# A further root phase amid the last chunk of a recurrent-attention step: scans spread from slot 37 to slot 46, sample columns set in groups, output products begun with their high passes

## The diff under test

A root phase is added at slot 36 (tiles 29 to 32); the one of slot 40 then has tiles 33 to 36. Scans are dealt out by a table: two each in slots 37 to 40, then one a slot in 41, 42, 44, 45 and 46. Slots 37, 38 and 39 get 1, 1 and 2 scans more than before, and the gate stage holds seven scans where it held eleven. The sample columns of decay and input are set by VectorE once for a group of tiles (1, 4 and 3 tiles), and ScalarE sets the root's column to 1 behind the root. The low splits of four output weights (it was two) are left until the last y value. The output stage takes the first half of product O0, then only the high-weight passes of the first half of O1 and O2, then the rest.

```diff
-SPLITS_WAIT = O0 - 2
+SPLITS_WAIT = O0 - 4
...
+MIDWAY = BASE + KT // 2
+LAST_SCANS = {0: 2, 5: 2, 6: 2, 7: 2, 8: 2, 9: 1, 10: 1, 11: 0, 12: 1, 13: 1, 14: 1}
...
 def root_tiles(s):
     if s == WAKE + LAG:
         return list(range(TILES - LAG, TILES))
+    if s == MIDWAY:
+        return list(range(BASE - LAG, s - LAG))
+    if s == WAKE:
+        return list(range(MIDWAY - LAG, s - LAG))
     if s % KT or not 0 < s <= WAKE:
         return []
     return list(range(max(0, s - KT - LAG), s - LAG))
...
 def scan_tiles(s):
-    if s == WAKE + LAG + 1:
-        return list(range(TILES - LAG, TILES))
     m = s % KT
-    if s < KT or s > WAKE + LAG:
+    if s < KT or s > BASE + max(LAST_SCANS):
         return []
+    if s >= BASE:
+        first = BASE - KT - LAG + sum(LAST_SCANS.get(i, 1) for i in range(s - BASE))
+        return list(range(first, first + LAST_SCANS.get(s - BASE, 1)))
     tiles = root_tiles(s - m)
-    if s >= WAKE:
-        return tiles[2 * m:2 * m + 2]
     return tiles[0:2] if m == 0 else tiles[m + 1:m + 2]
...
             def lru_roots(run):
-                for t in run:
-                    if t % KT in (0, KT - LAG):
-                        resets(t)
+                for first, end in GROUPS:
+                    if first in run:
+                        resets(first, end)
                 act.wait_ge(decay_done.sem, decay_done.at(run[-1] + 1))
                 part = TR[:, run[0] % KT:run[-1] % KT + 1, 0:flat(run[0])]
-                nc.scalar.activation(part, part, ACT.Sqrt, scale=0.25).then_inc(root_th.sem, len(run))
+                ins = nc.scalar.activation(part, part, ACT.Sqrt, scale=0.25)
+                if run[0] >= BASE:
+                    link(ins)
+                    at = part[:, :, SAMPLE_AT - 1]
+                    ins = nc.scalar.activation(at, at, ACT.Copy, scale=0.0, bias=1.0)
+                ins.then_inc(root_th.sem, len(run))
...
-                for run in runs[:1]:
+                for run in runs if m else runs[:1]:
                     lru_roots(run)
...
                 if t >= BASE:
-                    dve.wait_ge(damped.sem, damped.at(t + 1))
-                    v.memset(aa[:, SAMPLE_AT - 1:SAMPLE_AT], 0.0)
-                    link(v.tensor_copy(ti[:, SAMPLE_AT - 1:SAMPLE_AT], HST[:, n:n + 1]))
+                    dve.wait_ge(sample_set.sem, sample_set.at(sample_group(t)))
...
+            def sample_states(n0, n1):
+                dve.wait_ge(damped.sem, damped.at(BASE + n1))
+                dve.wait_ge(state_in.sem, state_in.at(2))
+                v.memset(AA[:, n0:n1, SAMPLE_AT - 1], 0.0)
+                v.tensor_copy(TI[:, n0:n1, SAMPLE_AT - 1], HST[:, n0:n1]).then_inc(sample_set.sem, 1)
...
                     if 0 <= t < TILES:
                         damp_input(t)
+                    for first, end in SAMPLE_GROUPS:
+                        if t == end - 1:
+                            sample_states(first - BASE, end - BASE)
                     for u in ripe:
                         scan(u)
...
+            def high_passes(p, k1):
+                j, row = weights_of(p - BASE)
+                of = operands(p)
+                pe.wait_ge(w_hi.sem, w_hi.at(j + 1))
+                if BEFORE[p] is not None:
+                    pe.wait_ge(proj_free.sem, proj_free.at(BEFORE[p] + 1))
+                for k in range(k1):
+                    for n, x in enumerate(of(k)):
+                        nc.tensor.matmul(bank(p), w_part(j, 0)[:, row + k, :], x, start=(k == 0 and n == 0), stop=False)
+
+            def low_passes(p, k1):
+                j, row = weights_of(p - BASE)
+                of = operands(p)
+                sem, n = lo_split(j)
+                pe.wait_ge(sem.sem, sem.at(n))
+                for k in range(k1):
+                    nc.tensor.matmul(bank(p), w_part(j, 1)[:, row + k, :], of(k)[0], start=False, stop=False)
...
-                    if m == 0:
-                        together(p, RING_BANKS, *((in_order("y0"), KT // 2) if kind == "O" else (in_order("y1"),)))
+                    if c == O0:
+                        half = KT // 2
+                        project(p, in_order("y0"), 0, half)
+                        for i in range(1, RING_BANKS):
+                            high_passes(p + i, half)
+                        project(p, in_order("y0"), half)
+                        for i in range(1, RING_BANKS):
+                            low_passes(p + i, half)
+                            project(p + i, None, half)
+                    elif m == 0:
+                        together(p, RING_BANKS, in_order("y1"))
```

More of the change, by code:

```diff
@@ L232 @@
 assert [t for s in range(KT * (LAST + 2)) for t in scan_tiles(s)] == list(range(TILES))
+GROUPS = []
+for _s in range(KT * (LAST + 2)):
+    for _t in root_tiles(_s):
+        if GROUPS and _t != root_tiles(_s)[0] and _t // KT == GROUPS[-1][0] // KT:
+            GROUPS[-1][1] = _t + 1
+        else:
+            GROUPS.append([_t, _t + 1])
+SAMPLE_GROUPS = [group for group in GROUPS if group[0] >= BASE]
 def resets_in(t):
@@ L240, in resets_to, with sample_group @@
 def resets_to(t):
-    return sum(len(resets_in(u)) for u in range(t + 1) if u % KT in (0, KT - LAG))
+    return sum(len(resets_in(first)) for first, _ in GROUPS if first <= t)
+def sample_group(t):
+    return sum(first <= t for first, _ in SAMPLE_GROUPS)
 UNITS = NKV * OWN_BLOCKS
@@ L488, in build @@
         gate_scaled = stage("gate_scaled")
-        root_th, reset_done = stage("root_th"), stage("reset_done")
+        root_th, reset_done, sample_set = stage("root_th"), stage("reset_done"), stage("sample_set")
         b_done, lru_done = stage("b_done"), stage("lru_done")
@@ L614, in input_term @@
                 pool.wait_ge(damped.sem, damped.at(t + 1))
+                if t >= BASE:
+                    pool.wait_ge(sample_set.sem, sample_set.at(sample_group(t)))
                 nc.gpsimd.tensor_tensor(ti, ti, tr, ALU.mult).then_inc(b_done.sem, 1)
@@ L816, in decays, with resets @@
                 nc.scalar.activation(aa, r, ACT.Exp, scale=C1[:, 0, n:n + 1], bias=C1[:, 0, n:n + 1]).then_inc(decay_done.sem, 1)
-            def resets(t):
+            def resets(t, end):
                 n = t % KT
-                to = KT - LAG if n == 0 else KT
                 if resets_in(t):
-                    act.wait_ge(damped.sem, damped.at(t - n + to))
+                    act.wait_ge(damped.sem, damped.at(end))
                 for i in resets_in(t):
-                    at = AA[:, n:to, RESETS[i][1]]
+                    at = AA[:, n:n + end - t, RESETS[i][1]]
                     nc.scalar.activation(at, at, ACT.Copy, scale=VEC[:, V_RESET + i:V_RESET + i + 1]).then_inc(reset_done.sem, 1)
             def lru_roots(run):
-                for t in run:
-                    if t % KT in (0, KT - LAG):
-                        resets(t)
+                for first, end in GROUPS:
+                    if first in run:
+                        resets(first, end)
                 act.wait_ge(decay_done.sem, decay_done.at(run[-1] + 1))
                 part = TR[:, run[0] % KT:run[-1] % KT + 1, 0:flat(run[0])]
-                nc.scalar.activation(part, part, ACT.Sqrt, scale=0.25).then_inc(root_th.sem, len(run))
+                ins = nc.scalar.activation(part, part, ACT.Sqrt, scale=0.25)
[4 more added lines that the diff above has]
+                ins.then_inc(root_th.sem, len(run))
             def gate_tanh(c, i, o=None):
@@ L1314, in _ @@
                         split_low(j)
[L1315 to L1318, removed]
             silu_first(KT - 1)
@@ L1323, in _ @@
                     split_low(j)
+            dve.wait_ge(lru_done.sem, lru_done.at(TILES))
+            v.tensor_copy(HSO[:], TI[:, :, FLAT - 1])
+            v.tensor_copy(HC[:], TI[:, :, PROMPT - 1]).then_inc(states_done.sem, 1)
             for c in range(O0, NPROD):
```

## What the kernel has to compute

```python
def _rg_lru(xc, h0, wr, br, wi, bi, lam):
    xf = xc.astype(jnp.float32)
    r = jax.nn.sigmoid(_block_diag(xf, wr, br))
    i = jax.nn.sigmoid(_block_diag(xf, wi, bi))
    log_a = -LRU_C * r * jax.nn.softplus(-lam)
    a = jnp.exp(log_a)
    b = jnp.sqrt(-jnp.expm1(2.0 * log_a)) * (i * xf)
    b = b.at[:, 0].add(a[:, 0] * h0)
    _, h = lax.associative_scan(combine, (a, b), axis=1)   # h[t] = a[t] * h[t-1] + b[t]
    return h, h[:, -1]

def _mixer_a(u, h0, conv_prev, w_in, cw, cb, wr, br, wi, bi, lam, w_out):
    xg = u @ w_in
    xb, gate = xg[..., :D_RNN], xg[..., D_RNN:]
    xc, conv_new = _causal_conv(xb, conv_prev, cw, cb)
    h, h_last = _rg_lru(xc, h0, wr, br, wi, bi, lam)
    y = (h * jax.nn.silu(gate)) @ w_out
    return y, h_last, conv_new
```

## The kernel as it stood

| what | value |
| --- | --- |
| time, median of 3 runs | 545.36 us (545.07 to 545.88) |
| profiled execution: time, span of the slowest core | 545.0 us, 543.2 us |
| spans of the other cores | 528.6 to 543.0 us |
| TensorE matmul busy | 510.4 us (94%) |
| VectorE, ScalarE, GpSimd busy | 427.7, 372.3, 269.8 us |
| last chunk (slots 32 to 39), about | 218 to 260 us of the span |
| gate stage (slots 40 to 47), about | 260 to 303 us of the span |
| output products begin | 303.3 us |

### Its profile

One profiled execution on the slowest core, in us unless ns is written; L12 is line 12 of the kernel. 1 busy time (PEld: TensorE's weight loads), 2 busy tenths in 40 slices (PEclk: granted clock), 3 DMA queues, 4 the chain that ended last, 5 costly groups with the idle time before them and its releaser, 6 DMA issues.

```text
span 543.2 us, 8622 instructions; the slowest of 8 cores (528.6 to 543.2 us)
## 1 busy us (share of the span) xinstructions
PE 510.4 (94%) x3083; PEld 486.4 (90%) x3083; DVE 427.7 (79%) x672; ACT 372.3 (69%) x667; POOL 269.8 (50%) x223
## 2 busy tenths in 40 slices
PE   7689999999999999999988999999999998889993
PEld 6479888999999999999977999999999986789992
DVE  3278999989999999999689777595566889469642
ACT  4467898899888988978983456465355567458441
POOL 0056535644873474469866524433043536736431
PEclk9889999999999999999998999999999999999997
DMA  2498462130234000232332174343346422247104
GB/s 103 164 289 118 42 42 38 34 62 19 30 31 49 11 1 1 78 116 78 116 101 95 40 222 170 129 132 101 135 136 196 140 74 79 79 134 234 40 1 78
DMA packets 22225, 50.83 MB, mean 94 GB/s; under 512 B 4136, under 2 KB 12072, under 8 KB 22056
## 3 DMA queue, kind: packets, MB, share of 16 engines
q1 hardware_dynamic: 22184, 50.30, 35.0%
HBM read 48.67 MB, written 1.62 MB: 93 GB/s over the span
## 4 chain that ended last, share of the span: by engine, by line
PE 33%; DVE 32%; ACT 16%; issue 9%; SPq 3%; POOL 3%; DMA 3%; ACTq 0%; POOLq 0%; DVEq 0%
PE psum L1446 30%; DVE conv_out L1087 9%; DVE root_then_scan L1121 5%; DVE operand_a L1053 3%; DMA w_ri_raw<-w_ri 3%; DVE w_split L1064 3%; DVE psum L1098 2%; DVE psum L1070 2%; SPq L529 2%; SPq L525 2%; ACT root_then_scan L835 2%; ACT decay L816 2%; ACT conv_out L798 1%; ACT L806 1%; ACT psum L806 1%
## 5 line engine op out<-in xcount | busy, mean ns | idle before, releaser
L1446 PE MATMUL psum<-operand_a,w_split 128*128 128x420 f32 (+4 forms) x1392 | 263.3, 343 | 13.5 <-DVE gate_tanh L1145 4.5
L1446 PEld LDWEIGHTS psum<-operand_a,w_split 128*128 128x128 f32 x1392 | 244.8, 190 | 23.7 <-DVE operand_a L1053 7.9
L1446 PE MATMUL psum<-operand_b_hi,w_split 128*128 128x260 f32 (+2 forms) x576 | 123.8, 304 | 2.0 <-issue 0.9
L608 POOL TENSOR_TENSOR square_sum<-square_sum,square 128x420 f32<-128x420 f32 (+3 forms) x55 | 61.5, 1118 | 83.9 <-ACT square L766 82.6
L1446 PEld LDWEIGHTS psum<-operand_b_hi,w_split 128*128 128x128 f32 x576 | 95.6, 188 | 4.4 <-issue 3.9
L1446 PE MATMUL psum<-operand_b_lo,w_split 128*128 128x260 f32 (+2 forms) x288 | 86.8, 301 | 0.0
L1087 DVE SCALAR_TENSOR_TENSOR conv_out<-psum,vec,conv_out 128x416 f32<-128x416 f32 (+1 forms) x120 | 76.3, 636 | 9.9 <-ACT conv_out L798 8.2
L1064 DVE TENSOR_TENSOR w_split<-w_raw,w_split 128x1024 fp32r<-128x1024 f32 x53 | 77.3, 1461 | 1.9 <-ACT w_split L752 1.9
L752 ACT ACTIVATE w_split<-w_raw 128x1024 fp32r<-128x1024 f32 x68 | 71.2, 1049 | 7.8 <-DMA w_raw<-w_big 7.7
L622 POOL TENSOR_TENSOR conv_lo<-conv_out,conv_hi 128x416 fp32r<-128x416 f32 (+1 forms) x40 | 44.2, 1105 | 63.3 <-ACT conv_hi L758 63.0
L615 POOL TENSOR_TENSOR input_then_h<-input_then_h,root_then_scan 128x416 f32<-128x416 f32 (+1 forms) x40 | 52.7, 1330 | 17.8 <-ACT root_then_scan L835 17.8
(11 more groups left out here) (167 smaller groups left out, 762.6 us busy)
## 6 DMA issues: line engine op xcount, KB each, us to landing
w_raw<-w_big SPq DMA_DIRECT2D x68, 512.0 KB, 3.7
x_then_resid<-x SPq DMA_DIRECT2D x24, 210.0 KB, 5.8
w_pairs_raw<-w_pairs SPq DMA_DIRECT2D x8, 256.0 KB, 3.3
x_then_resid<-x SPq DMA_DIRECT2D x8, 208.0 KB, 12.2
x_then_resid<-x SPq DMA_DIRECT2D x8, 194.0 KB, 4.6
y_out<-x_then_resid SPq DMA_DIRECT2D x4, 260.0 KB
w_ri_raw<-w_ri SPq DMA_DIRECT2D x1, 1024.0 KB, 13.8
p_raw<-p SPq DMA_DIRECT2D x1, 388.0 KB, 7.1
```

The lines of the kernel that those rows point to most:

```text
L608: nc.gpsimd.tensor_tensor(ACC[:, 0:w], ACC[:, 0:w], SQ[:, k % 2, 0:w], ALU.add).then_inc(added[o].sem, 1)
L1446: ins = nc.tensor.matmul(bank(p), w_part(j, part)[:, row + k, :], x, start=(k == 0 and n == 0), stop=(k == nk - 1 and n == 2))
```

## Measured

New time over old: 1.0072, so slower.

The changed kernel is slower: the ratio of its times to those of the kernel before is 1.0072 (95% interval 1.0047 to 1.0096), which on 545.4 us is 3.9 us (2.6 to 5.2). Only executions in which no group of cores ran at a visibly lower clock are compared: 13 of 20 of the changed kernel, with a median of 549.7 us, and 19 of 20 of the kernel before, with 545.4.

A forecast was written before the change was run, and what follows sets the result against it. VectorE was taken to hold TensorE in the gate stage: 6.5 us won there less 3 us of new last-chunk stalls, about 3.3 us off, gave 542.1 us, range 539.0 to 546.0 (faster 0.68, same 0.13, slower 0.19).

The forecast's parts named there:

- TensorE's waits and the lower clock there: Gate stage: TensorE waits 1.89, 2.32 and 0.95 us, clock 0.66 after the first; about 6.5 us, nearly all waits ended.
- the high passes first: Output stage: they only spare a wait for the late low splits and are worth nothing by themselves.
- the 3 us of new stalls in the last chunk: Slots 37 to 42: TensorE stalls an estimated 3 us because of moved scans, input terms and the root phase.
- 7 to 9 us behind: Last chunk: VectorE falls some 7 to 9 us behind under the moved scans and added root phase.
- three-slot lag: Last chunk: TensorE has slack through running three slots behind; new stalls estimated at only 3 us.
- Moved scans: Gate stage to last chunk: four scans of about 1.65 us, 6.6 us landing on nearly full VectorE and GpSimd.
- small savings: Ahead of the last y value: some small column writes leave VectorE, besides 9.7 us of scans and low splits.
- priced by its loads: Last chunk: the added root phase brings two more table loads, 2.56 us, that hold up the next tile's tanh.
- The other side named by the prediction: Last chunk: saturated GpSimd and VectorE stall TensorE 9 us, gate stage returns only 6.5, giving 548 us; slower had 0.19.

## Review

### Why the prediction was wrong

- **Main cause.** The change is slower because the root phase added at slot 36 (roots of four tiles between two table loads) stops ScalarE's tanh of the next tile, and with it VectorE for 4.4 us, inside a chunk where VectorE was busy 4.90 of 5 us. VectorE does not make this up, and TensorE waits for what hangs on VectorE's last taps. With that phase and every scan in its old slot, the stretch from the last chunk's start to the output products took 89.6 us, without the phase 86.0: 3.6 us (3.2 where only cores with the same clock at the end of the gate stage are compared) of the 4.95 by which the change lengthens this stretch (85.6 to 90.55 us). With the phase's square roots replaced by copies, so that no function table is loaded there, the changed kernel's stretch was 3.0 us shorter. The Trainium skill, ScalarE: Activation LUTs, section "Table sets: the hidden batching unit", counts sqrt behind exp as a switch of tables and advises to batch by set; the trace agrees on the switch, with two loads for each added phase. The Trainium skill, ScalarE: Activation LUTs, section "What ACT_TABLE_LOAD costs", puts a switch at a load of about 1283 ns and a drain of about 1380 ns; the trace agrees on the load, 1.28 us, but without both loads the phase took ScalarE 2.36 us instead of 5.18, 1.41 us for each switch, and the measurement decides.
- **The second cause** is the two scans in slot 39. With that slot free of scans, the stretch was 2.65 us shorter. VectorE ends the last convolution taps late, ScalarE stands 3.61 us for them at slot 40, and in its fixed order two roots, a table load and the tanh of tile 37 wait behind. With only the instruction that waits, the high part of the last convolution tile, moved behind the decay, the stretch was 2.0 us shorter and TensorE's wait 3.67 us instead of 5.59.
- **Right: what the gate stage holds.** The prediction put TensorE's waits and the lower clock there at 6.5 us, and had the moved scans end them. The stage fell from 31.5 to 24.9 us, 6.6 us, on the profiled cores. It was the scans that did it: with them put back, waits of 2.01, 1.61 and 2.04 us returned, though two of the four low splits and most column writes had left VectorE's order there. Right too: what follows the output products' start was unchanged. The prediction held the high passes first to be worth nothing; with the grouped columns and late splits, but without the phase and the moved scans, the stretch was 86.0 us against 85.6. The high passes were not run alone.
- **Wrong: the step that failed is the 3 us of new stalls in the last chunk.** They were 11.8 us: the matmuls behind the last gate products came that much later after the chunk's start. TensorE waited 10.5 us in five waits, where it had waited 0.66, and the rest is matmuls that took longer. The prediction had VectorE fall 7 to 9 us behind and set most of this off against slack of TensorE "through its three-slot lag". VectorE's last taps came 13.6 us later in the stretch (58.0 instead of 44.4 us behind the reciprocal), and at the last tile there was no slack: the kernel before already waited 0.66 us there. At tile 35 there was some, as its low part had been ready 3.0 us ahead of its matmul; with the phase it came 5.0 us later, and TensorE waited 1.95. But slack at the earlier tiles saves nothing when the last gate products wait all the same.
- **Why VectorE's lag was 13.6 us and not 7 to 9.** Moved scans were priced at 1.65 us each, 6.6 us in all. In slots 37 and 38 the price was about right (3.38 us for two scans instead of 1.65 for one); in slot 39 the sample columns and the two scans took 0.67, 1.92 and 3.11 us, 5.7 us by themselves. The column write of a group, counted among small savings, was no saving there: in slot 39 without scans it took 2.38 us. The phase was priced by its loads, 2.56 us; it costs VectorE 4.4 us, since VectorE needs the tanh at the head of each slot and ScalarE had only 0.8 us in 5 free. This showed when the column writes were moved behind the scan of slot 35: the scan was 2.05 us shorter and VectorE's wait for the tanh 2.19 us longer.
- **The other side named by the prediction**, that the last chunk stalls TensorE by the whole moved work and the gate stage gives back only 6.5 us, was right in its sum and only in part in its cause. It put the stalls at 9 us, and they were 11.8. It blamed full VectorE and GpSimd, where the largest part came from ScalarE's phase; the three waits that end with GpSimd, 2.95 us in all, lie ahead of the last wait, which sets the end: in two kernels with and without the first two of them the gate products ended equally long, 6.8 us, behind VectorE's last taps.
- **What stays open.** The parts do not add up as single costs, since each run moves what the others wait for: root phase 3.6 us, then the scans of slots 37 and 38 win 1.7, then those of slot 39 cost 2.65, and the rest 0.4. A kernel that keeps the phase and the scans of slots 37 and 38, but has neither the scans in slot 39 nor ScalarE's old order there, was not run.

### What to carry to other kernels

Work moved out of a stage that waits has to be priced where it lands: look at the busy shares of every engine there, and at the last product of the stage, since slack ahead of the earlier ones saves nothing when that one already waits. A phase that switches function tables holds up every engine that needs the next tanh: here 5.2 us of ScalarE cost VectorE 4.4. In an engine that works in order, ask of each instruction that may wait which ones stand behind it; moving one of them back here was worth 2.0 us.

### What the runs showed of the hardware

In these traces a scan of VectorE and a low split of GpSimd hold each other up, and the one that starts later takes longer. Their timelines at slot 35, before:

```profile
240.06 1.08 DVE L1121 TENSOR_TENSOR_SCAN root_then_scan<-decay,root_then_scan,input_then_h 128x416 f32<-128x416 f32 x1
...
240.14 3.20 POOL L600 TENSOR_TENSOR w_split<-w_raw,w_split 128x1024 fp32r<-128x1024 f32 x1
```

and after, where a column write of 0.15 us ahead of the scan let the split start first:

```profile
236.32 3.13 DVE L1145 TENSOR_TENSOR_SCAN root_then_scan<-decay,root_then_scan,input_then_h 128x416 f32<-128x416 f32 x1
...
236.17 2.40 POOL L620 TENSOR_TENSOR w_split<-w_raw,w_split 128x1024 fp32r<-128x1024 f32 x1
```

Whichever starts 0.08 or 0.15 us later is longer, by 0.8 us (the split, 3.20 against 2.40) or 2.05 us (the scan, 3.13 against 1.08). The Trainium skill, SBUF — State Buffer, section "Who interferes with whom", has it that "Issue order, not op shape, decides who blocks"; these rows agree. In this kernel the 2.05 us cost next to nothing by themselves: with the column write behind the scan the scan took 1.08 us again, VectorE waited 2.19 us longer for ScalarE, and the stretch was 0.45 us shorter.

A column write can be held up as well. In the kernel without the phase and without the moved scans, the write of 5 columns that began 0.06 us behind a split of 2.39 us took 2.37 us; the write of one column, begun 0.05 us behind the split at 236.17 above, took 0.15 us.

The lower clock is seen in the rows as well: after TensorE had stood for 5.59 us the granted clock was 0.50 (1.2 of 2.4 GHz) between 276 and 281 us, and the first gate-product matmul took 0.67 us where one that followed a wait of 1.24 us took 0.44.
